# Seven block products for the first two up blocks of each MLP chunk in a two-layer encoder trunk

## The chip, the cores and the metric

The kernel runs on one core of a Trainium2 chip. The metric is the device time of one execution in microseconds (us). TensorE is called PE here, VectorE DVE, ScalarE ACT, GpSimd POOL and SyncE SP.

## What is computed

A trunk of two layers on 256 tokens of width 2048, all in float32. Each layer is a mixer and an MLP, both with a residual; the MLP's hidden width is 8192.

```python
h = rmsnorm(x, norm_mlp_w[layer])
x = x + sqrelu_mlp(h, mlp_w_up[layer], mlp_w_down[layer])

def sqrelu_mlp(h, w_up, w_down):
    u = jax.nn.relu(h @ w_up)
    return (u * u) @ w_down
```

Layer 0's mixer is retention beside a gated linear recurrence, layer 1's is windowed attention; each ends in an output projection of four column blocks.

## The kernel before

**Blocks.** The work is a row of 89 blocks (`BLOCKS`, numbered b from 0). A block is a product of the 256 tokens (two tiles of 128) with 512 columns of a weight matrix over K = 2048. It goes in 8 halves of K = 256. A weight half is 128x1024 numbers in SBUF (`raw`), and each number is split in two parts that PE takes at full precision: ACT writes `w_hi` (`cut_hi`, L733), DVE writes `w_lo` = raw - w_hi (`cut_lo`, L976). The left side is split the same way (`a_hi`, `a_lo`, `b_hi`, `b_lo`). PE then does three matmuls (hi by hi, lo by hi, hi by lo: L1399 to L1401) for each of two K tiles and two token tiles, 12 matmuls of 128x512 to a half.

**Steps, ring and lead.** Every engine runs through the same list of steps. `w_hi` and `w_lo` are a ring of four halves. At step k each of ACT and DVE first does the side work of that step (`post`), then cuts the half of step k + 4. A cut waits until PE has finished the step whose place in the ring it takes. So a pair of cuts can be at most four steps ahead, and what `post` does at step k stands in its engine's queue ahead of the cut of step k + 4. SP loads `raw` in units of two halves (1 MB); a unit's place is free once its second half is cut by DVE.

**The MLPs.** They start at block 16 (`MLP0`, layer 0) and 57 (`MLP1`, layer 1). Each has four chunks of 2048 hidden columns, and a chunk has four up blocks (up0 to up3) and four down blocks. Ahead of each MLP stand the four blocks of an output projection (res0 to res3). The blocks from up1 of one chunk to up0 of the next are the body of a hardware loop (`run_slots`).

**Pairs.** In the first three chunks the down blocks go in two pairs (`PAIRS0`, `PAIRS1`). In a pair, two blocks (L and R) share the first quarter of K: the 2 x 2 x 2 block products there are done as seven products instead of eight. DVE forms four sums of weight halves in place (`add_weights`, L987 to L994) and four sums of token blocks (`add_tokens`), and intermediate results are added to x from PSUM (`add_part`, L1003) while the pair runs. A product (P1 to P7, `product`, L1425 to L1427) has 6 matmuls, a half 12. The pair's 20 steps are

```python
PAIR_STEPS = [("P", 1), ("L", 2), ("P", 5), ("L", 3), ("P", 2), ("P", 6), ("P", 4), ("L", 4), ("P", 7),
              ("L", 5), ("P", 3), ("R", 2), ("R", 3), ("R", 4), ("R", 5), ("R", 6), ("R", 7), (None, 0),
              ("L", 6), ("L", 7)]
```

where ("L", 2) is the third half of block L and (None, 0) an empty step.

**Behind a block.** While PE is in block b, ACT and DVE treat block b - 1. For an up block ACT scales it with relu out of PSUM (`leave`, L783) and squares it (L788), DVE turns it in 16 instructions of 32 partitions each, four quadrants by four (`turn_quadrants`, L1219), ACT writes `b_hi` (L741) and DVE `b_lo` (L1029). For a res block DVE adds it to x (L1238), ACT sums squares for the next norm (`square_sums`, L753), DVE turns 16 pieces, and the result goes to `a_hi` (L743, L744) and `a_lo` (L1033). `late(b)` says by how many steps this is put off.

**What PE waits for at the start of an MLP.** The left side of an MLP's first blocks is what the res blocks left:

```python
if b in STATIONARY_STARTS:
    pe.wait_ge(turned_out, slot.count(N_TURNED, -1, INIT_HALVES))
```

`STATIONARY_STARTS` has MLP0 and MLP1 in it, before and after the change. With -1 the count takes in all blocks up to b - 2: up0's first matmul waits until DVE has written `a_lo` of res2. What res3 left is waited for later (before: at the first step of up1).

## Time and profile before

| what | value |
|---|---|
| median of 3 runs | 1995.06 us (1993.35 to 1995.22) |
| profiled execution, its own time | 1995.09 us |
| its span, first to last instruction | 1993.3 us |
| PE matmul busy | 1984.1 us, 100% |
| DVE busy | 1581.1 us, 79% |
| ACT busy | 1066.0 us, 53% |
| granted PE clock, mean | 0.999 |

The span is the time between the first and the last instruction that the profiler saw; the execution's own time is 1.8 us longer. Busy shares are means over the whole span. Where a row of the trace says "idle before <-X", the engine stood idle until X, which released it; a wait for several semaphores is put down to the last of them.

### The profile page before, as it was taken

The page shows a single profiled execution, that of the slowest core. Times are in us where ns is not written, and L with a number is a line of the kernel's source. Part 1 is how long each engine was busy: PE and PEld are TensorE (multiplying, and loading weights), DVE is VectorE, ACT ScalarE, POOL GpSimd, SP SyncE. Part 2 cuts the span into 40 slices and gives each one's busy share as a digit, 9 for nine tenths or more (in the row PEclk, how much of TensorE's full clock was granted, in tenths as well). Part 3 has the DMA queues.
Part 4 walks back from the last instruction along what each step waited for, and adds up shares of the span by engine and source line. Part 5 has one row for each costly group of instructions (what it writes and reads, how often), then busy time and mean ns, then how long its engine had stood idle before and what let it go on. Part 6 is the DMA issues. An engine that isn't in the chain of part 4 may idle for free.

```text
span 1993.3 us, 25055 instructions
## 1 busy us (share of the span) xinstructions
PE 1984.1 (100%) x9089; PEld 1638.8 (82%) x9089; DVE 1581.1 (79%) x2190; ACT 1066.0 (53%) x1402; POOL 45.1 (2%) x55
## 2 busy tenths in 40 slices
PE   9999999999999999999999999999999999999998
PEld 7888888888888888888888878888888888888887
DVE  6777678989769868976889887989858876985875
...
PEclk9999999999999999999999999999999999999999
...
GB/s 306 177 182 205 181 165 203 202 172 192 217 199 170 168 249 182 184 206 190 211 190 186 174 154 165 182 197 152 197 247 191 188 206 189 148 218 226 187 205 112
DMA packets 191758, 382.50 MB, mean 192 GB/s; under 512 B 6328, under 2 KB 7616, under 8 KB 191552
## 3 DMA queue, kind: packets, MB, share of 16 engines
...
## 4 chain that ended last, share of the span: by engine, by line
PE 98%; DVE 1%; issue 0%; ACT 0%; DMA 0%; ACTq 0%
PE acc L1399 26%; PE acc L1400 26%; PE acc L1401 26%; PE bank L1399 3%; PE bank L1400 3%; PE bank L1401 3%; PE acc L1426 1%; PE acc L1425 1%; PE acc L1427 1%; DVE area L1219 1%; PE bank L1427 1%; PE bank L1425 1%; PE bank L1426 1%; PE bank L1515 0%; PE bank L1592 0%; PE bank L1616 0%
## 5 line engine op out<-in xcount | busy, mean ns | idle before, releaser
L976 DVE TENSOR_TENSOR w_lo<-raw,w_hi 128x1024 fp32r<-128x1024 f32 x744 | 899.8, 1223 | 354.4 <-ACT w_hi L733 350.1
L733 ACT ACTIVATE w_hi<-raw 128x1024 fp32r<-128x1024 f32 x744 | 777.2, 1059 | 716.7 <-PE acc L1401 562.4
L1399 PE MATMUL acc<-w_hi,a_hi 128*128 128x512 f32 x1552 | 607.1, 391 | 0.0
L1401 PE MATMUL acc<-w_hi,a_lo 128*128 128x512 f32 x1552 | 604.1, 389 | 0.0
L1400 PE MATMUL acc<-w_lo,a_hi 128*128 128x512 f32 x1552 | 604.0, 389 | 0.0
L1399 PEld LDWEIGHTS acc<-w_hi,a_hi 128*128 128x128 f32 x1552 | 291.5, 188 | 61.2 <-issue 0.9
L1401 PEld LDWEIGHTS acc<-w_hi,a_lo 128*128 128x128 f32 x1552 | 291.4, 188 | 60.8
L1400 PEld LDWEIGHTS acc<-w_lo,a_hi 128*128 128x128 f32 x1552 | 291.4, 188 | 59.9
L1399 PE MATMUL acc<-w_hi,b_hi 128*128 128x512 f32 x784 | 305.7, 390 | 0.0
L1400 PE MATMUL acc<-w_lo,b_hi 128*128 128x512 f32 x784 | 305.3, 389 | 0.0
L1401 PE MATMUL acc<-w_hi,b_lo 128*128 128x512 f32 x784 | 305.0, 389 | 0.0
L1219 DVE STREAM_TRANSPOSE turn<-stage 32x256 f32<-32x256 f32 x512 | 223.0, 436 | 7.8
L1399 PEld LDWEIGHTS acc<-w_hi,b_hi 128*128 128x128 f32 x784 | 147.2, 188 | 32.2 <-issue 0.9
L1401 PEld LDWEIGHTS acc<-w_hi,b_lo 128*128 128x128 f32 x784 | 147.2, 188 | 30.7
L1400 PEld LDWEIGHTS acc<-w_lo,b_hi 128*128 128x128 f32 x784 | 147.2, 188 | 30.2
L1400 PE MATMUL bank<-w_lo,b_hi 128*128 128x512 f32 x288 | 112.5, 391 | 0.0
L1399 PE MATMUL bank<-w_hi,b_hi 128*128 128x512 f32 x288 | 112.5, 391 | 0.0
L1401 PE MATMUL bank<-w_hi,b_lo 128*128 128x512 f32 x288 | 112.3, 390 | 0.0
L741 ACT ACTIVATE b_hi<-turn 128x512 fp32r<-128x512 f32 x64 | 37.0, 625 | 112.5 <-DVE turn L1219 112.5
L1219 DVE STREAM_TRANSPOSE turn<-x 32x256 f32<-32x256 f32 x192 | 83.6, 435 | 2.9
L1399 PEld LDWEIGHTS bank<-w_hi,b_hi 128*128 128x128 f32 x288 | 54.0, 188 | 12.1
L1401 PEld LDWEIGHTS bank<-w_hi,b_lo 128*128 128x128 f32 x288 | 54.1, 188 | 11.7
(240 smaller groups left out, 1296.8 us busy)
## 6 DMA issues: line engine op xcount, KB each, us to landing
raw<-in_mlp_w_up SPq DMA_DIRECT2D x128, 1024.0 KB, 5.4
raw<-in_mlp_w_down SPq DMA_DIRECT2D x128, 1024.0 KB, 5.1
...
```

Source lines behind the costliest of these rows:

```text
L733: nc.scalar.activation(w_hi[:, ring(b, h)], raw[:, q, 2 * e:2 * e + 2, :], ACT.Copy).then_inc(hi_ready, 2 if what == ("R", HALVES - 1) else 1)
L741: nc.scalar.activation(hi[:, kt:kt + 2, :], src, ACT.Copy).then_inc(turned_hi, 1)
L976: nc.vector.tensor_tensor(w_lo[:, ring(b, h)], raw[:, q, 2 * e:2 * e + 2, :], w_hi[:, ring(b, h)].bitcast(F32), ALU.subtract).then_inc(lo_ ...
L1219: ins = nc.vector.transpose(dst[f * QUAD:(f + 1) * QUAD, :, :, a, :], src[a * QUAD:(a + 1) * QUAD, :, :, f, :])
L1399: nc.tensor.matmul(a, xh, wh, start=first, stop=False, skip_group_check=joins)
L1400: nc.tensor.matmul(a, xh, wl, start=False, stop=False, skip_group_check=joins)
L1401: ins = nc.tensor.matmul(a, xl, wh, start=False, stop=last, skip_group_check=joins)
L1425: nc.tensor.matmul(a, xh, wh, start=first, stop=False, skip_group_check=True)
L1426: nc.tensor.matmul(a, xh, wl, start=False, stop=False, skip_group_check=True)
L1427: ins = nc.tensor.matmul(a, xl, wh, start=False, stop=False, skip_group_check=True)
```

## The change

**Up pairs.** The first two up blocks of each of the four chunks (`UP0`, `UP1`) become a pair with seven products, in both layers: eight new pairs beside the twelve of down blocks. The first 13 steps (`MIXED`) are those of a down pair; then come L6, L7, the empty step and R4 to R7, so that the left block (up0, in PSUM `bank`) ends first. An up block has no x to be added to, so `add_part` copies the intermediate results to two tiles of their own (`part_l`, `part_r`), and `sum_pair` adds the end of each block to them. The token sums of an MLP's input are formed once (`add_up_tokens`, two blocks ahead of the MLP) and kept in `s_up`; ACT and DVE split them into `s_hi`, `s_lo` anew ahead of each up pair (`up_tokens`, `up_tokens_rest`).

**ACT carries pieces.** For up1, up2 and up3 of every chunk ACT no longer squares 128x512 twice: it squares in 16 instructions of 32x256, each of which reads one quadrant of partitions and writes to another (`squares`), and DVE turns the whole in 4 instructions of 128x256 (`turn_shifted`). up0 is squared in two and turned in 16 as before. The three blocks res1, res2 and res3 ahead of each MLP go the same way, with a copy in place of a square (`move_res`). Tables (`SQUARES_...`, `RES_AT`, `RES_MOVED_AT`) give the number of pieces at each step. In front of an MLP the square sums of res3 and the root are put off to steps 11 and 13 of up0 (`LAST_SUMS_AT`).

**PE's waits.** The wait for what res3 left stands now at L6 of the first up pair of each MLP; the wait for res2 at its first matmul is as before. P5 of an up pair waits for `s_lo` (`up_lo`). An output bank is given by a table (`ACC_OF`, `LEFT`).

The core of the diff:

```diff
-QUADRANTS_PAIR = {6: 4, 7: 4, 8: 4, 9: 4}
+QUADRANTS_UP = {3: 4, 4: 4, 6: 4, 7: 4}
+SQUARES_UP0 = {2: 2}
+SQUARES_UP1 = {1: 2, 2: 4, 3: 2, 4: 4, 5: 4}
+SQUARES_AT = {0: 4, 1: 6, 2: 6}
+SQUARES_PAIR = {3: 2, 4: 2, 5: 2, 6: 2, 7: 2, 8: 2, 9: 2, 10: 2}
+RES_AT = {2: 1, 3: 3, 4: 1, 5: 1, 6: 1, 7: 4, 8: 1, 9: 4}
+RES_MOVED_AT = {1: 2, 2: 4, 3: 4, 4: 4, 5: 2}
+LAST_SUMS_AT = 11
...
+UP0 = {m + PERIOD * c for m in (MLP0, MLP1) for c in range(CHUNKS)}
+UP1 = {b + 1 for b in UP0}
+DOWN0 = {m + PERIOD * c + COLS + 2 * n for m in (MLP0, MLP1) for c in range(PAIR_CHUNKS) for n in range(2)}
+DOWN1 = {b + 1 for b in DOWN0}
+PAIRS0, PAIRS1 = UP0 | DOWN0, UP1 | DOWN1
...
+MIXED = [("P", 1), ("L", 2), ("P", 5), ("L", 3), ("P", 2), ("P", 6), ("P", 4), ("L", 4), ("P", 7),
+         ("L", 5), ("P", 3), ("R", 2), ("R", 3)]
+DOWN_STEPS = MIXED + [("R", 4), ("R", 5), ("R", 6), ("R", 7), (None, 0), ("L", 6), ("L", 7)]
+UP_STEPS = MIXED + [("L", 6), ("L", 7), (None, 0), ("R", 4), ("R", 5), ("R", 6), ("R", 7)]
+STEP_OF = {what: k for k, what in enumerate(MIXED)}
+DOWN_UNITS = [("L", 0), ("R", 0), ("L", 1), ("L", 2), ("R", 1), ("R", 2), ("R", 3), ("L", 3)]
+UP_UNITS = [("L", 0), ("R", 0), ("L", 1), ("L", 2), ("R", 1), ("L", 3), ("R", 2), ("R", 3)]
...
+LEFT = {side_block(b, "L"): (b in DOWN0 and b not in FIRST_PAIRS) for b in PAIRS0}
...
+    if b + 1 in FIRST_PAIRS or b + 1 in (MLP0, MLP1):
         return 1
     if b in PAIRS1 and b + 1 in PAIRS0:
         return STEP_OF["R", 3]
+    if b in UP0 | UP1:
+        return 1
...
+def squares_at(b):
+
+    if before_mlp(b):
+        return RES_AT
+    if moved_by_act(b):
+        return {k + late(b): n for k, n in RES_MOVED_AT.items()}
+    if b in UP0 | UP1:
+        return SQUARES_UP0 if b in UP0 else SQUARES_UP1
+    return SQUARES_PAIR if b + 1 in FIRST_PAIRS else {k + late(b): n for k, n in SQUARES_AT.items()}
+
+
+def before_mlp(b):
+
+    return b + 1 in (MLP0, MLP1)
+
+
+def moved_by_act(b):
+
+    return any(m - COLS < b < m for m in (MLP0, MLP1))
...
+        return max(squares_at(b)) + 1
+    if kind == "up":
+        return max(QUADRANTS_UP) + 1 if b in UP0 else max(squares_at(b)) + 2
+    return max(quadrants_at(kind, b)) + 1 if kind in BY_QUADRANT else TURN_AT[kind] + 1 + late(b)
+
+
+def turn_at(kind, b):
+
+    return out_at(kind, b) - (kind == "up")
...
+        shifted = take(QUADRANTS, TT * NB // QUADRANTS).rearrange("p a (t k c) -> p a t k c", t=TT, k=COLS)
+        s_sum = take(4, 2, P)
+        s_up = take(4, 2, P)
+        part_l = take(TT, NB)
+        part_r = take(TT, NB)
...
+            def squares(slot, k):
+
+                b = slot.b - 1
+                at = squares_at(b)
+                if k not in at:
+                    return
+                if k == min(at):
+                    act.wait_ge(evac_act, slot.count(N_EVAC_ACT, 0))
+                if b in UP0:
                     for tt in range(TT):
-                        act.wait_ge(evac_act, slot.count(N_EVAC_ACT, -1, tt + 1))
-                        nc.scalar.activation(stage[:, tt, :], stage[:, tt, :], ACT.Square).then_inc(squared, 1)
+                        ins = nc.scalar.activation(part_l[:, tt, :], part_l[:, tt, :], ACT.Square)
+                    ins.then_inc(squared, 1)
+                    return
+                src = up_stage(b).rearrange("p t (k f c) -> p t k f c", k=COLS, f=QUADRANTS)
+                done = sum(n for tick, n in at.items() if tick < k)
+                for n in range(done, done + at[k]):
+                    a, f = divmod(n, QUADRANTS)
+                    ins = nc.scalar.activation(shifted[f * QUAD:(f + 1) * QUAD, a], src[a * QUAD:(a + 1) * QUAD, :, :, f, :],
+                                               ACT.Square)
+                if k == max(at):
+                    ins.then_inc(squared, 1)
+
+            def move_res(slot, k, j):
+
+                b = slot.b - 1
+                at = squares_at(b)
+                if k not in at:
+                    return
+                if k == min(at):
+                    act.wait_ge(evac_dve, slot.count(N_EVAC_DVE, 0))
+                src = x[:, :, j * NB:(j + 1) * NB].rearrange("p t (k f c) -> p t k f c", k=COLS, f=QUADRANTS)
+                done = sum(n for tick, n in at.items() if tick < k)
+                for n in range(done, done + at[k]):
+                    a, f = divmod(n, QUADRANTS)
+                    ins = nc.scalar.activation(shifted[f * QUAD:(f + 1) * QUAD, a], src[a * QUAD:(a + 1) * QUAD, :, :, f, :],
+                                               ACT.Copy)
+                if k == max(at):
+                    ins.then_inc(res_moved, 1)
...
+            def up_tokens(slot):
+
+                act.wait_ge(up_added, 1 if slot.b < MLP1 - 1 else 2)
+                if slot.b in DOWN0:
+                    act.wait_ge(half_used, slot.halves(STEP_OF["P", 3] + 1))
+                nc.scalar.activation(s_hi[:, :, :, :], s_up[:, :, :, :], ACT.Copy).then_inc(up_hi, 1)
...
+                if slot.b - 2 in UP0 | UP1:
+                    behind(Slot(slot.b - 1, slot.i), NSTEP[slot.b - 1] + k)
+                behind(slot, k)
...
+                        if b in UP0:
+                            ins = nc.vector.tensor_copy((part_l, part_r)[side][:, tt, :], accumulator(right, src))
+                        else:
+                            j = BLOCKS[b + side][1]
+                            xs = x[:, tt, j * NB:(j + 1) * NB]
+                            ins = nc.vector.tensor_tensor(xs, xs, accumulator(right, src), ALU.add)
+                        ins.then_inc(part_added, 1)
...
+            def sum_pair(slot, b):
+
+                part = up_stage(b)
+                dve.wait_ge(part_added, slot.pairs(4, 4, pair_of(b)[0]))
+                for tt in range(TT):
+                    nc.vector.tensor_tensor(part[:, tt, :], part[:, tt, :], accumulator(b, tt),
+                                            ALU.add).then_inc(pair_summed, 1)
...
+            def add_up_tokens(slot):
+
+                whole = part_l.rearrange("p t n -> p (t n)").rearrange("p (k s) -> p k s", k=4)
+                dve.wait_ge(turned_out, slot.count(N_TURNED, -1, INIT_HALVES))
+                link(nc.vector.tensor_tensor(whole, a_hi[:, 0:4, :].bitcast(F32), a_lo[:, 0:4, :].bitcast(F32), ALU.add))
+                (a11, a21), (a12, a22) = token_pieces(
+                    whole.rearrange("p (m k) (t s) -> p m t k s", m=2, t=TT))
+                s1, s2, s3, s4 = (s_up[:, n] for n in range(4))
+                link(nc.vector.tensor_tensor(s1, a21, a22, ALU.add))
+                nc.vector.tensor_tensor(s3, a11, a21, ALU.subtract)
+                link(nc.vector.tensor_tensor(s2, s1, a11, ALU.subtract))
+                nc.vector.tensor_tensor(s4, a12, s2, ALU.subtract).then_inc(up_added, 1)
...
+            def turn_shifted(slot, k, kind):
+
+                b = slot.b - 1
+                if b in UP0 or k != turn_at(kind, b):
+                    return
+                dve.wait_ge(turned_out, slot.count(N_TURNED, -1, INIT_HALVES))
+                if kind == "up":
+                    dve.wait_ge(squared, slot.count(N_SQUARED, 0))
+                else:
+                    dve.wait_ge(res_moved, sum(moved_by_act(n) for n in range(b + 1)))
+                dst = turn.rearrange("p m (k t a c) -> p t (m k) a c", k=2, t=TT, a=QUADRANTS)
+                for a in range(QUADRANTS):
+                    ins = nc.vector.transpose(dst[:, :, :, a, :], shifted[:, a])
+                ins.then_inc(turned, 2)
...
+                if p == 5 and b in UP0:
+                    pe.wait_ge(up_lo, slot.ups(1))
...
-                    if b in FIRST_PAIRS and k == LAST_TURNED_AT:
+                    if (b in FIRST_PAIRS and what == ("R", 6)) or (b in (MLP0, MLP1) and what == ("L", 6)):
```

Three places show how the instructions move. The first is DVE's queue from the last step of res2's block to P2 of the first up pair of layer 1 (the sums and turns that follow are of res2; `raw<-raw` is a sum of weight halves, `area<-acc` a copy to `part_l`). Before:

```order
L1238 TENSOR_TENSOR x<-x,acc 128x512 x2
L976 TENSOR_TENSOR w_lo<-raw,w_hi 128x1024
L1219 STREAM_TRANSPOSE turn<-x 32x2x4x32 x4
L976 TENSOR_TENSOR w_lo<-raw,w_hi 128x1024
L1219 STREAM_TRANSPOSE turn<-x 32x2x4x32 x6
L976 TENSOR_TENSOR w_lo<-raw,w_hi 128x1024
L1219 STREAM_TRANSPOSE turn<-x 32x2x4x32 x6
L976 TENSOR_TENSOR w_lo<-raw,w_hi 128x1024
L1033 SCALAR_TENSOR_TENSOR a_lo<-turn,vecs,a_hi 128x256 x4
L976 TENSOR_TENSOR w_lo<-raw,w_hi 128x1024 x4
```

and in the changed kernel, from the cuts of res3's last halves on:

```order
L1142 TENSOR_TENSOR w_lo<-raw,w_hi 128x1024 x3
L1153 TENSOR_TENSOR raw<-raw 128x1024
L1142 TENSOR_TENSOR w_lo<-raw,w_hi 128x1024
L1157 TENSOR_TENSOR raw<-raw 128x1024
L1440 STREAM_TRANSPOSE turn<-area 128x2x4x32 x4
L1237 SCALAR_TENSOR_TENSOR a_lo<-turn,vecs,a_hi 128x256 x4
L1142 TENSOR_TENSOR w_lo<-raw,w_hi 128x1024
L1155 TENSOR_TENSOR raw<-raw 128x1024
L1142 TENSOR_TENSOR w_lo<-raw,w_hi 128x1024
L1172 COPY area<-acc 128x512
L1142 TENSOR_TENSOR w_lo<-raw,w_hi 128x1024
L1160 TENSOR_TENSOR raw<-raw 128x1024
```

Res2's turn and `a_lo` now stand behind the cuts of P1 and L2 and behind two sums of weights; before, the turn stood spread over steps 1 to 3 of res3's block, and `a_lo` ahead of the cut of up0's first half.

The second is ACT's queue in the first up pair of layer 1, from the cut of P6 to the cut of L6 (`area<-x` is a piece of res3 that is carried):

```order
L932 ACTIVATE area<-x 32x256
L840 ACTIVATE w_hi<-raw 128x1024
L932 ACTIVATE area<-x 32x256 x3
L840 ACTIVATE w_hi<-raw 128x1024
L932 ACTIVATE area<-x 32x256
L840 ACTIVATE w_hi<-raw 128x1024
L932 ACTIVATE area<-x 32x256
L840 ACTIVATE w_hi<-raw 128x1024
L932 ACTIVATE area<-x 32x256
L840 ACTIVATE w_hi<-raw 128x1024
L932 ACTIVATE area<-x 32x256 x4
L840 ACTIVATE w_hi<-raw 128x1024
```

These cuts are those of P4, L4, P7, L5, P3 and R2; one more piece, the cut of R3, four pieces and the cut of L6 follow. Before, ACT had no piece to carry here, only cuts and two square sums.

The third is PE at L6 of the same pair:

```order
L1633 MATMUL acc<-w_hi,a_hi 128x512
L1634 MATMUL acc<-w_lo,a_hi 128x512
L1635 MATMUL acc<-w_hi,a_lo 128x512
L1633 MATMUL bank<-w_hi,a_hi 128x512 [waits lo_ready,turned_out]
L1634 MATMUL bank<-w_lo,a_hi 128x512
```

The first `bank` matmul of L6 is the one that now waits for what res3 left.

## Rows read from the trace of the kernel before

**Rows 1.** The page: span, busy time, slices of PE's granted clock

```profile
span 1993.3 us, 25055 instructions
PE 1984.1 (100%) x9089; PEld 1638.8 (82%) x9089; DVE 1581.1 (79%) x2190; ACT 1066.0 (53%) x1402; POOL 45.1 (2%) x55
...
PEclk9999999999999999999999999999999999999999
```

**Rows 2.** Waits: engine and line, what it waited for, us, times, longest

```profile
ACT w_hi L733 <- PE acc L1401: 562.4, 369, 4.3
DVE w_lo L976 <- ACT w_hi L733: 350.1, 261, 4.1
...
PEld acc L1399 <- DVE w_lo L976: 0.3, 2, 0.2
```

**Rows 3.** Busy time by stretch: us, each engine (instructions), PEclk

```profile
500.00:600.00 100.00, 100.00 (x441) 82.50 (x440) 67.58 (x75) 45.23 (x47) 0.00 (x0) 1.00 0.60 202
```

**Rows 4.** Groups by form: line, shapes, count, busy us, mean ns, idle before

```profile
L976 DVE TENSOR_TENSOR w_lo<-raw,w_hi 128x1024 fp32r<-128x1024 f32 x744 | 899.8, 1223 | 354.4 <-ACT w_hi L733 350.1
L1268 DVE COPY area<-bank 128x512 f32<-128x512 f32 x12 | 7.7, 683 | 0.0
L1162 DVE MEMSET bank<- 64x512 f32 x4 | 1.9, 485 | 0.6 <-DVE b_lo L1157 0.5
L1287 DVE MEMSET junk<- 128x512 f32 x1 | 0.5, 485 | 0.9 <-PEq L1723 0.9
L733 ACT ACTIVATE w_hi<-raw 128x1024 fp32r<-128x1024 f32 x744 | 777.2, 1059 | 716.7 <-PE acc L1401 562.4 <-DMA raw<-in_mlp_w_down 56.4 <-PE bank L1401 40.3
L788 ACT ACTIVATE stage<-stage 128x512 f32<-128x512 f32 x64 | 36.7, 626 | 0.0
L808 ACT ACTIVATE area<-area 128x256 f32<-128x256 f32 x8 | 3.3, 418 | 1.9 <-DVE area L1110 1.8
```

**Rows 5.** Timeline of DVE in layer 0's first chunk, second down pair

```profile
523.25 1.22 DVE L976 TENSOR_TENSOR w_lo<-raw,w_hi 128x1024 fp32r<-128x1024 f32 x1
524.38 0.68 DVE L1003 TENSOR_TENSOR x<-x,acc 128x512 f32<-128x512 f32 x1
524.98 3.49 DVE L976 TENSOR_TENSOR w_lo<-raw,w_hi 128x1024 fp32r<-128x1024 f32 x3
...
528.99 2.35 DVE L976 TENSOR_TENSOR w_lo<-raw,w_hi 128x1024 fp32r<-128x1024 f32 x2
```

**Rows 6.** Timeline of PE there, at the start of P4

```profile
526.39 0.40 PE L1425 MATMUL bank<-w_hi,b_hi 128*128 128x512 f32 x1
```

**Rows 7.** Timeline of ACT there, at the cuts of L5 and R4

```profile
526.59 1.06 ACT L733 ACTIVATE w_hi<-raw 128x1024 fp32r<-128x1024 f32 x1 [0.18 <-PE acc L1427]
...
536.69 1.06 ACT L733 ACTIVATE w_hi<-raw 128x1024 fp32r<-128x1024 f32 x1 [3.12 <-DMA raw<-in_mlp_w_down]
```

**Rows 8.** Timeline of DVE in res3's block of layer 1, res2's turn

```profile
1287.99 2.69 DVE L1219 STREAM_TRANSPOSE turn<-x 32x256 f32<-32x256 f32 x6
1290.71 1.22 DVE L976 TENSOR_TENSOR w_lo<-raw,w_hi 128x1024 fp32r<-128x1024 f32 x1
1291.86 1.66 DVE L1033 SCALAR_TENSOR_TENSOR a_lo<-turn,vecs,a_hi 128x256 fp32r<-128x256 f32 x4
```

**Rows 9.** Timeline of ACT there

```profile
1290.71 0.51 ACT L743 ACTIVATE a_hi<-turn,vecs 128x256 fp32r<-128x256 f32 x1 [4.12 <-DVE turn L1219]
1291.13 0.49 ACT L744 ACTIVATE a_hi<-turn,vecs 128x256 fp32r<-128x256 f32 x1
...
1292.33 1.04 ACT L733 ACTIVATE w_hi<-raw 128x1024 fp32r<-128x1024 f32 x1
```

**Rows 10.** Timeline of PE there, first matmul of up0

```profile
1296.21 0.39 PE L1399 MATMUL acc<-w_hi,a_hi 128*128 128x512 f32 x1
```

**Rows 11.** The chain in order of time: start, us, what (pairs of 128x512 matmuls)

```profile
8.52 0.85 PE acc L1458 x2
...
11.12 0.46 PE acc L1458 x2
```

More of the change, by code:

```diff
@@ L125, with pair_of, unit_free, side_block @@
 SUM_COUNT = {5: 1, 7: 2, 6: 3, 4: 4}
-LAST_TURNED_AT = STEP_OF["R", 6]
+def pair_of(b):
+    first = b if b in PAIRS0 else b - 1
+    steps, units = (UP_STEPS, UP_UNITS) if first in UP0 else (DOWN_STEPS, DOWN_UNITS)
+    return first, steps, steps.index((None, 0)), units
+def unit_free(b, n):
+    _, steps, _, units = pair_of(b)
+    if n < 2:
+        return STEP_OF["P", 4 if n == 0 else 3] + 1
+    side, g = units[n]
+    return steps.index((side, 2 * g + 1)) + 1
+def side_block(b, side):
+    first = pair_of(b)[0]
+    return first + (side == ("R" if first in UP0 else "L"))
+LEFT = {side_block(b, "L"): (b in DOWN0 and b not in FIRST_PAIRS) for b in PAIRS0}
 WOVEN = ({MIX_OUT0, QKV0, ATT_OUT0}
          | {m + COLS * n for m in (MLP0, MLP1) for n in range(2 * CHUNKS)}) - PAIRS0
-NSTEP = [PAIR_SPLIT if b in PAIRS0 else len(PAIR_STEPS) - PAIR_SPLIT if b in PAIRS1 else HALVES
+NSTEP = [pair_of(b)[2] if b in PAIRS0 else len(pair_of(b)[1]) - pair_of(b)[2] if b in PAIRS1 else HALVES
          for b in range(NBLK)]
 STEP0 = [sum(NSTEP[:b]) for b in range(NBLK + 1)]
+def banks_of_blocks():
+    out, last = [], 1
+    for b in range(NBLK):
+        if b not in LEFT and not (b in DOWN0 and b not in FIRST_PAIRS):
+            last = 1 - last
+        out.append(last)
+    return out
+ACC_OF = banks_of_blocks()
 def ring(b, k):
@@ L148, in pair_step, with counts @@
 def pair_step(b, k):
-    if b in PAIRS0:
-        return PAIR_STEPS[k]
-    if b in PAIRS1:
-        return PAIR_STEPS[PAIR_SPLIT + k]
-    return None
+    if b not in PAIRS0 | PAIRS1:
+        return None
+    _, steps, split, _ = pair_of(b)
+    return steps[k + (split if b in PAIRS1 else 0)]
+def counts(b, k):
+    return 2 if b in PAIRS0 and k == NSTEP[b] - 1 else 1
 def weight_at(b, k):
@@ L162, in weight_at @@
     side, h = what
-    first = b if b in PAIRS0 else b - 1
+    first, _, _, units = pair_of(b)
     if side == "P":
@@ L240 @@
 SUMS_AT = {1: 0, 2: 1, 4: 2, 5: 3}
+N_PAIR_SUMS = [TT * sum(p < b for p in UP0 | UP1) for b in range(NBLK + 1)]
 N_EVAC_ACT = total(BY_ACT, TT)
@@ L272, in pairs, with ups @@
     def pairs(self, per, n, b=None):
-        return self.plus(per * sum(p < (self.b if b is None else b) for p in PAIRS0) + n, 2 * per)
+        return self.plus(per * sum(p < (self.b if b is None else b) for p in PAIRS0) + n, 3 * per)
+    def ups(self, n):
+        return self.plus(sum(p < self.b for p in UP0) + n, 1)
     def chunks(self, per, n):
@@ L762, in leave @@
                 b = slot.b - 1
-                act.wait_ge(half_used, slot.halves(late(b)))
+                if b not in UP0 | UP1:
+                    act.wait_ge(half_used, slot.halves(late(b)))
                 if b > 0 and BLOCKS[b - 1][0] in DIRECT:
@@ L1194, in turn_quadrants @@
             def turn_quadrants(slot, k, kind, j):
-                at = {tick + late(slot.b - 1): n for tick, n in quadrants_at(kind, slot.b - 1).items()}
+                at = quadrants_at(kind, slot.b - 1)
                 if k not in at:
@@ L1228, in post, with behind @@
             def post(slot, k):
+                if slot.b < 1:
+                    return
+                if slot.b - 2 in UP0 | UP1:
+                    behind(Slot(slot.b - 1, slot.i), NSTEP[slot.b - 1] + k)
+                behind(slot, k)
+                if slot.b in PAIRS0:
+                    add_part(slot, k)
+                if slot.b - 2 + COLS in FIRST_PAIRS and k == 5:
+                    dve.wait_ge(tokens_added, slot.chunks(4, 4))
+                if slot.b - 3 + COLS in FIRST_PAIRS and k == 2:
+                    tokens_rest(slot)
+                if slot.b + 2 in (MLP0, MLP1) and k == 3:
+                    add_up_tokens(slot)
+                if (slot.b + 1 in (MLP0, MLP1) and k == 2) or (slot.b in DOWN0 - FIRST_PAIRS and k == STEP_OF["R", 3] + 1):
+                    up_tokens_rest(slot)
+            def behind(slot, k):
                 b = slot.b - 1
-                if b < 0:
-                    return
                 kind, j = BLOCKS[b]
@@ L1386, in products @@
                     side, h = what
-                    b = slot.b + (side == "L") - (slot.b in PAIRS1)
-                    begins = what == PAIR_STEPS[1]
+                    b = side_block(slot.b, side)
+                    begins = what == MIXED[1]
                 joins = what is not None
```

144 lines of the change are left out of this document (79 added, 65 removed).

## The prediction, made before the changed kernel ran

> **What bounds the kernel now.** I read the page first. PE is busy for 1984.1 of 1993.3 us, and its granted clock is at the upper level, 2.4 GHz, in every slice [rows 1]. A busy PE need not be a PE at its peak, so the list of waits comes next: PE waited 0.3 us in all for halves that DVE had not cut, and the two engines that feed it wait for it or for each other: ACT 562.4 us for PE to free a place in the ring, DVE 350.1 us for ACT [rows 2]. PE sets the time, and nothing but fewer or shorter matmuls can shorten it. A stretch in the MLP gives the price of one: 441 matmuls in 100 us, 0.2268 us each [rows 3]. A half (12) takes 2.72 us, a product (6) 1.36.
>
> **What is removed.** A pair has 7 products of 6 matmuls where 4 halves of 12 stood: 42 instead of 48. With 8 new pairs that is 48 matmuls x 0.2268 = **10.9 us**. All of it lies on the path, as long as the other two engines keep up. If they always did, the profiled execution of 1995.09 us would become 1984.2. (It lies 0.03 us off the median of the runs, so the sum is made against it and holds for both.)
>
> **What is added, on the mean.** Over a chunk of 171 us DVE gets 3 more cuts (1.22 each), 4 sums of weights at the same size, 4 copies of 0.68, 4 additions of 0.68 and one more split of token sums (1.22): 15.2 us [rows 4, 5]. It loses 48 quadrant turns (0.45 from one to the next [rows 8]) and gets 12 whole ones. Whole turns of 128x256 do not occur before. Between bounds of 0.45 (a 64x512 and a 128x512 memset both take 485 ns [rows 4], so partitions cost nothing) and 4 x 0.45 = 1.8 (four quadrants one after another) I take 0.45, by the memsets: DVE saves 48 x 0.45 - 12 x 0.45 = 16.2 us, and its load stays where it was. ACT gets 3 cuts (1.06) and 48 pieces of 32x256. The nearest rows are 128x256 at 418 ns and 128x512 at 626 [rows 4]; I take 0.418, or 0.33 from start to start, since ACT's instructions overlap by 0.09 (0.51 long, 0.42 apart [rows 9]), and keep 0.626 as the upper bound. Six squares go, so ACT grows by some 20 us in 171. Neither becomes the bound on the mean.
>
> The Trainium skill (VectorE: DVE Perf Modes, "The three transpose paths") says that DVE turns each 32x32 block by itself in a grid of four by four. By this a whole turn is four quadrants side by side, and costs what the memset rows suggest.
>
> **Where up pairs stand like down pairs.** The tight place of a pair is where products follow one another. In the second down pair DVE's cut for P4 ends at 524.98 + 1.22 = 526.20 [rows 5] and PE starts P4 at 526.39 [rows 6]: 0.19 us to spare, in all six such pairs. Up pairs of chunks two to four follow a down pair in the same way; DVE's queue there is the same instruction by instruction, with copies for additions, and the new split (1.22) stands behind R3, in steps of 2.72. SP's loads follow in the same order with the same waits, except that L3's unit takes the place of R2's; POOL has no part in it. I cost the six at nothing. If the cover of 0.19 fails by 0.5 us in each, that is 3 us. Going down the steps of up1 to up3 with the prices above, the worst place is ACT at up3's steps 0 to 2: up2's two scaled copies (0.6 each), 16 pieces (5.5) and 3 cuts (2.9) are 9.6 us in 8.2. A pair of cuts that starts as early as the ring lets it is ready 3 x 2.72 - 0.2 - 1.1 - 1.2 = 5.7 us ahead, so nothing of this reaches PE.
>
> **Where they do not: the start of each MLP.** Take T = 0 as the moment at which PE could start P1 of the first up pair. Ring rule: ACT may start the cut of L2 when PE ends step 5 of res3, 0.2 us after (PE starts P4 at 526.39 and ACT 526.59 [rows 6, 7]): at -5.44 + 0.2 = -5.2. DVE's cut starts 1.1 later, at -4.1. From there its queue runs without a gap: the cut and a sum, 1.13 each from start to start [rows 5], to -1.9; res2's four turns, to -0.1; then `a_lo`, which waits for ACT's `a_hi`. Two of those take 0.95, two more end at 1.7, and the last two `a_lo` 0.85 after [rows 8, 9]: 2.6 in all, to 2.5. PE's first matmul waits for res2's `a_lo`. Before, this was ready at 1293.52, 2.7 us ahead of 1296.21 [rows 8, 10]. So **PE starts P1 2.5 us late**.
>
> Then DVE does the cuts of P5, L3, P2, two sums and a copy (5 x 1.13 + 0.6), and adds res3 to x (2 x 0.6): to 10.0. ACT's first piece of res3 waits for that. Up to the cut of P3, ACT has 7 pieces and 5 cuts: 7 x 0.33 + 5 x 0.97 + some 0.4 = 7.6, to 17.6; DVE cuts P3 behind L5, to 19.0. Now the load of L3's unit goes out, since its place in `raw` is free only then. In the down pair ACT's cut of the unit at the same step starts 5.35 us after that cut (528.99 + 2.35 to 536.69, waiting for the DMA [rows 5, 7]). So ACT's cut of L6 starts at 24.4. DVE cuts L6 (1.1 + 1.13), and only then turns res3 (1.8) and writes `a_lo` (2.6): 31.0. PE wants L6 after 42 + 72 = 114 matmuls, at 25.9. **It is 5.2 us late in all**, 2.5 of it at P1 and 2.7 at L6. The stalls between are smaller and covered by the first.
>
> That is layer 0. In layer 1 `late` puts res1's turn off by a step, to step 7 of res2's block, right ahead of res3's block, in whose first steps ACT has `s_hi`, 2 pieces and the square sums beside its cuts (4.4 us in a step of 2.72). ACT is then still some 0.9 us behind when the cut of L2 could start: **6.1 us**. Together 11.3, with a gain of 10.9: **+0.4 us, 1995.5 us**. The price of a late piece is uncertain by 1 us and that of the DMA too, so 1.5 for each MLP: this case by itself spans 1992.5 to 1998.5.
>
> **Rivals.**
>
> *The waits are hidden (faster).* For: the trace shows a queue that comes out 0.19 us ahead in six places, so my two sums could be late by errors that all point one way; the whole of the L6 term hangs on a DMA (2 us of it) and on pieces that no row shows. Against: the P1 term has no free price in it. With P1's wait but no L6 wait it is 1984.2 + 5.9 = 1990; with neither 1984.2. Chance 0.30.
>
> *A piece costs what 128x512 does (slower).* The pieces read with runs of 32 numbers and cross partitions, which no ACT row does. At 0.626 each, 4 pieces and a cut make 3.2 us in steps of 2.72 ahead of the MLP, so res2's turn comes 2.2 later, and 7 pieces up to P3 add 1.5: 3.7 for each MLP, 2003 us. It decides from 0.1 us more a piece, where the loss passes 14.9 us. Chance 0.08.
>
> *PE's clock falls at the waits (slower).* At 8.52 two matmuls take 0.85, at 11.12 two take 0.46 [rows 11]: the lower level, 1.2 GHz, beside the upper, when PE had hardly begun. If each of four waits brought back such a stretch (some 3 us, so 7 matmuls at 0.2 more), that is 1.4 x 4 = 5.7: 2001. Against: pauses of 2.5 us do not occur in the trace. Chance 0.05. The Trainium skill (TensorE: Matmul & The Clock Gate, section "HAM oscillation — how this bites in real kernels") says that idle gaps of PE bring the throttle back; no row here shows it.
>
> *The six tight places fail too (slower).* 3 us on top of 1995.5 is 1998.5; with 1 us each 2001.5. Chance 0.05.
>
> *The change doesn't do what it says.* Its queue has 750 matmuls in a chunk for 756 before, so this is out.
>
> **How the numbers follow.** The main case has 0.52. About 4 us (0.2%) is what a measurement can tell from no change: faster is below 1991.1, slower above 1999.1. Faster is the first rival (0.30) with a trace of the main case: 0.31. Slower is the others' upper ends: 0.14. The rest, 0.55, is no difference. The range takes in the main case, the first rival down to half of its gain, and the lower ends of the slower ones: 1986.5 to 2001.
>
> **What would show it.** Per layer a wait of PE for `a_lo` of 2 to 4 us at the first product, and another of 2 to 3 us at the first `bank` matmul of L6, beside a wait of ACT for a DMA; 0 elsewhere; pieces at 0.42, whole turns at 0.44. If PE waits at neither place and the time is 1984, my reading of the queues is wrong. If it waits in later chunks, the comparison with down pairs is.

## The result: slower than before, and the profile after

The changed kernel takes 2005.45 us (median of 6 runs, 2004.6 to 2007.3), the kernel before 1995.14 beside it (6 runs, 1993.35 to 1995.6): ratio 1.0055, interval 1.0042 to 1.0068. The prediction was 1995.5 with a range up to 2001; the time lies 10 us above the one and outside the other.

The page of the changed kernel, answering to [rows 1]: the span is 10.8 us longer, PE has its 48 matmuls less, ACT works 209 us more and DVE 52 less.

```profile
span 2004.1 us, 25374 instructions
PE 1981.9 (99%) x9041; PEld 1631.7 (81%) x9041; DVE 1529.1 (76%) x1968; ACT 1275.2 (64%) x1866; POOL 45.1 (2%) x55
```

The list of waits answers to [rows 2], where PE had 0.3 us for a cut:

```profile
DVE w_lo L1142 <- ACT w_hi L840: 413.4, 305, 3.0
ACT w_hi L840 <- PE acc L1635: 333.1, 214, 4.3
...
PE acc L1661 <- DVE a_lo L1237: 7.2, 1, 7.2
...
PE acc L1661 <- issue: 4.2, 1, 4.2
PE bank L1633 <- DVE a_lo L1237: 1.9, 2, 1.1
```

L1661 is the first matmul of each triple of a product, and `bank` at L1633 here that of L6. PE stands twice at P1, 4.2 us in layer 0 and 7.2 in layer 1, and twice at L6, 0.8 and 1.1, and nowhere else for longer than before. (The 4.2 are put down to "issue"; the rows below show `a_lo` as the last to come there too.)

To see all of it, take from the time between the first and the last block matmul the number of block matmuls x 0.2268. What is left is 54.2 us before and 76.0 after (most of it the mixers' smaller matmuls, the same in both): +21.8. With the gain of 10.9 taken off, 10.9 stays, which is the difference of the spans (10.8) within 0.1. The 21.8 are: 4.4 + 7.3 at P1 (from start to start, less one matmul: 385.54 to 390.13 and 1300.38 to 1307.94), 1.0 + 1.3 at L6, 2.8 + 1.4 in matmuls behind P1 at the lower clock, 8 x 0.33 = 2.6 in the pairs beside their matmuls' price, and 1.0 spread over small ones. Busy time by stretch (PE, PEld, DVE, ACT, POOL, then the granted clock and the DMA's share and GB/s) shows both P1 places:

```profile
380.00:390.00 10.00, 5.93 (x27) 4.57 (x25) 7.62 (x12) 5.85 (x11) 0.00 (x0) 0.96 0.33 106
390.00:400.00 10.00, 9.87 (x31) 7.89 (x32) 9.25 (x11) 4.67 (x7) 0.00 (x0) 0.70 0.00 0
400.00:410.00 10.00, 10.00 (x45) 8.14 (x44) 6.87 (x8) 9.37 (x16) 0.00 (x0) 1.00 0.38 113
...
1298.00:1308.00 10.00, 2.83 (x14) 2.03 (x12) 7.74 (x13) 5.85 (x11) 0.00 (x0) 0.80 0.32 105
1308.00:1318.00 10.00, 10.00 (x38) 8.09 (x39) 9.97 (x11) 5.28 (x8) 0.00 (x0) 0.86 0.00 0
```

Where 45 matmuls fit into 10 us at full clock, 31 and 38 fit behind the waits. The clock is back by 396 and by 1311.

Why is P1 late? ACT in res3's block of layer 0. L932 are the pieces of res2, L860 the square sums, L1002 `s_hi`:

```profile
367.95 1.04 ACT L1002 ACTIVATE s_hi<-area 128x1024 fp32r<-128x1024 f32 x1
369.70 0.85 ACT L932 ACTIVATE area<-x 32x256 f32<-32x256 f32 x2 [0.71 <-DVE x L1473]
...
371.95 1.05 ACT L840 ACTIVATE w_hi<-raw 128x1024 fp32r<-128x1024 f32 x1
373.02 1.70 ACT L932 ACTIVATE area<-x 32x256 f32<-32x256 f32 x4
374.73 1.06 ACT L840 ACTIVATE w_hi<-raw 128x1024 fp32r<-128x1024 f32 x1
375.82 1.69 ACT L932 ACTIVATE area<-x 32x256 f32<-32x256 f32 x4
...
382.26 1.06 ACT L840 ACTIVATE w_hi<-raw 128x1024 fp32r<-128x1024 f32 x1
387.40 0.51 ACT L850 ACTIVATE a_hi<-turn,vecs 128x256 fp32r<-128x256 f32 x1 [4.08 <-DVE turn L1440]
```

Four pieces take 1.70 us, 0.43 each: unlike the `a_hi` of [rows 9] they do not overlap. Four pieces and a cut take 374.73 to 377.52, 2.80 us, where PE's step has 2.72. ACT enters the block late and has no step in which to catch up. The first `a_hi` of res0, res1 and res2, each at the same step of its block, stand at 340.86, 363.42 and 387.40, so ACT's rounds are 22.6 and 24.0 us long, where PE's block is 8 x 2.72 = 21.77 us (run 12 returns to this):

```profile
340.86 0.51 ACT L850 ACTIVATE a_hi<-turn,vecs 128x256 fp32r<-128x256 f32 x1 [2.79 <-DVE turn L1423]
...
363.42 0.51 ACT L850 ACTIVATE a_hi<-turn,vecs 128x256 fp32r<-128x256 f32 x1 [2.63 <-DVE turn L1440]
```

The cut at 382.26 is that of L2; PE was ready for P1 at 385.77, so it comes 3.5 ahead, not 5.2. DVE behind it stands idle once, for the 0.97 us in which ACT scales `a_hi`; `a_lo` is done at 388.35 + 1.68 = 390.03, and PE starts at 390.13:

```profile
382.55 1.22 DVE L1153 TENSOR_TENSOR raw<-raw 128x1024 f32<-128x1024 f32 x1
383.68 1.22 DVE L1142 TENSOR_TENSOR w_lo<-raw,w_hi 128x1024 fp32r<-128x1024 f32 x1
384.82 1.22 DVE L1157 TENSOR_TENSOR raw<-raw 128x1024 f32<-128x1024 f32 x1
385.95 1.42 DVE L1440 STREAM_TRANSPOSE turn<-area 128x256 f32<-128x256 f32 x4
388.35 1.68 DVE L1237 SCALAR_TENSOR_TENSOR a_lo<-turn,vecs,a_hi 128x256 fp32r<-128x256 f32 x4 [0.97 <-ACT a_hi L851]
```

### The profile page after: what moved, and what is told of

The parts are those of the page before. It is cut to its first block, busy times and chain, and to the rows that moved or that the text cites. A ratio compares the mean times of both kernels' runs of the same rounds, so it can differ in the third digit from the quotient of the medians.

```text
span 2004.1 us, 25374 instructions
## 1 busy us (share of the span) xinstructions
PE 1981.9 (99%) x9041; PEld 1631.7 (81%) x9041; DVE 1529.1 (76%) x1968; ACT 1275.2 (64%) x1866; POOL 45.1 (2%) x55
## 4 chain that ended last, share of the span: by engine, by line
PE 93%; DVE 3%; ACT 2%; issue 1%; DMA 1%; ACTq 0%; SPq 0%
PE acc L1633 21%; PE acc L1634 21%; PE acc L1635 21%; PE bank L1633 5%; PE bank L1634 5%; PE bank L1635 5%; PE acc L1661 2%; PE acc L1662 2%; PE acc L1663 2%; ACT w_hi L840 1%; DVE w_lo L1142 1%; PE bank L1663 1%; PE bank L1661 1%; PE bank L1662 1%; ACT area L932 1%
## 5 line engine op out<-in xcount | busy, mean ns | idle before, releaser
L1633 PE MATMUL acc<-w_hi,a_hi 128*128 128x512 f32 x1232 | 482.8, 392 | 0.0
L1634 PE MATMUL acc<-w_lo,a_hi 128*128 128x512 f32 x1232 | 479.7, 389 | 0.0
L1635 PE MATMUL acc<-w_hi,a_lo 128*128 128x512 f32 x1232 | 479.6, 389 | 0.0
L1633 PE MATMUL acc<-w_hi,b_hi 128*128 128x512 f32 x784 | 306.1, 390 | 0.0
L1633 PEld LDWEIGHTS acc<-w_hi,a_hi 128*128 128x128 f32 x1232 | 231.4, 188 | 49.2 <-issue 0.9
L1635 PEld LDWEIGHTS acc<-w_hi,a_lo 128*128 128x128 f32 x1232 | 231.2, 188 | 48.4
L1634 PEld LDWEIGHTS acc<-w_lo,a_hi 128*128 128x128 f32 x1232 | 231.3, 188 | 47.5
L1633 PEld LDWEIGHTS acc<-w_hi,b_hi 128*128 128x128 f32 x784 | 147.1, 188 | 32.8 <-issue 2.2
L1633 PE MATMUL bank<-w_hi,b_hi 128*128 128x512 f32 x288 | 112.6, 391 | 0.0
L915 ACT ACTIVATE area<-stage 32x256 f32<-32x256 f32 x256 | 106.3, 415 | 3.9
L1633 PE MATMUL bank<-w_hi,a_hi 128*128 128x512 f32 x192 | 76.0, 396 | 1.9 <-DVE a_lo L1237 1.9
L1634 PE MATMUL bank<-w_lo,a_hi 128*128 128x512 f32 x192 | 75.6, 394 | 0.0
L1635 PE MATMUL bank<-w_hi,a_lo 128*128 128x512 f32 x192 | 75.4, 393 | 0.0
L1633 PEld LDWEIGHTS bank<-w_hi,b_hi 128*128 128x128 f32 x288 | 54.0, 188 | 12.4
```

The costliest lines, as they stand in the source:

```text
L915: ins = nc.scalar.activation(shifted[f * QUAD:(f + 1) * QUAD, a], src[a * QUAD:(a + 1) * QUAD, :, :, f, :], ACT.Square)
L1633: nc.tensor.matmul(a, xh, wh, start=first, stop=False, skip_group_check=joins)
L1634: nc.tensor.matmul(a, xh, wl, start=False, stop=False, skip_group_check=joins)
L1635: ins = nc.tensor.matmul(a, xl, wh, start=False, stop=last, skip_group_check=joins)
```

## The experiments

All times stand beside runs of the kernel before on the same chip (medians 1993.45 to 1995.17). The start of a run varies by up to 2 us (PE begins its second block at 32.2 to 34.4 us), so spans of single executions are compared only through the stretches named.

**1. PE's wait for res2 moved from P1 to L4.**

```diff
-pe.wait_ge(turned_out, slot.count(N_TURNED, -1, INIT_HALVES))
+pe.wait_ge(turned_out, slot.count(N_TURNED, -2 if b in (MLP0, MLP1) else -1, INIT_HALVES))
...
+if b in (MLP0, MLP1) and what == ("L", 4):
+    pe.wait_ge(turned_out, slot.count(N_TURNED, -1, INIT_HALVES))
```

> PE's wait for the third residual block (K tiles 8 to 11) is moved from P1 to L4, the first step that reads these tiles, six steps later; nothing else changes. Theory (the late turn of the third block at P1 is the loss): the waits of 4.4 and 7.3 us go, and with them the 2.9 + 1.4 us of matmuls at the half clock, 16.0 us in all; layer 1 keeps 1 to 2 us because its cuts are themselves late there. 1990 to 1993 us, the granted clock at 1.0 throughout. Rival A (the clock falls whatever PE waits for, by the product steps themselves): only the 11.7 us of waits go, 1994 to 1996, with a stretch at 0.5 still there. Rival B (the fourth block at L6 is late by as much once PE is early): the waits come back at L6, 2001 or more.

2008.59 us, ratio 1.007 (1.0056 to 1.0084): no gain at all, the theory falls. PE starts P1 at once and then waits for cuts (at L3, P6 and L4), and at L6:

```profile
PE acc L1661 <- DVE w_lo L1142: 5.6, 3, 3.4
PE bank L1633 <- DVE a_lo L1237: 4.4, 2, 2.3
PE bank L1633 <- DVE w_lo L1142: 2.8, 5, 0.6
```

What PE saved at P1 it had given back by L6. The wait was where the lateness of two other engines was paid, not what made it.

**2. res1 and res2 turned by DVE again** (`moved_by_act` true for res3 alone, wait at P1).

```diff
-    return any(m - COLS < b < m for m in (MLP0, MLP1))
+    return before_mlp(b)
```

> Second and third residual block turned by DVE in 16 quadrants again, as before the change; ACT moves only the fourth, whose turn lies beside the first up pair. PE's wait stays at P1. Theory (ACT's pieces have a pitch of 0.43 us, so 4 pieces and a cut take 2.80 us against a step of 2.72, and ACT, late at the start of the block, never catches up): both P1 waits nearly go and the clock stays at 1.0; 16 us less than the changed kernel, 1988.5 to 1991. Rival (DVE, with the weight sums beside the quadrants, is what is late at P1): the waits stay at over 3 us each and the time at 2002 or more.

2001.67 us, ratio 1.0038 (1.0024 to 1.0051). 3.8 us less, not 16. P1 starts on time in both layers, but DVE is now full beside the pair, and PE waits at P6, P4, L4 and, by 2.3 and 2.9 us, at L6. In front of the MLPs it stands for cuts too, where the token sums (S sums) stand in DVE's queue beside quadrants: 0.9 us in layer 0, at the last step of res2's block, and 2.3 in layer 1, at that step and the next. DVE from 386 to 397, full to the last tenth:

```profile
386.00:397.00 11.00, 10.19 (x44) 7.90 (x44) 11.00 (x13) 5.24 (x8) 0.00 (x0) 1.00 0.00 0
```

**3. PE's wait filled with matmuls that are thrown away** (P1 writes over them). It shows the clock apart from the wait.

```diff
+if b in (MLP0, MLP1):
+    pe.wait_ge(lo_ready, slot.halves(1))
+    for _ in range(18 if b == MLP0 else 31):
+        nc.tensor.matmul(accumulator(side_block(b, "R"), 1), a_hi[:, 0, 0:P], w_hi[:, ring(b, 0), 0, :],
+                         start=True, stop=True, skip_group_check=True)
```

> The changed kernel, but ahead of its wait at P1 PE runs matmuls whose product is thrown away (P1 overwrites it): 18 in layer 0 (18 x 0.2268 = 4.1 us), 31 in layer 1 (7.0 us). The waits stay as long as they are, but PE is busy in them. Theory (the clock falls because PE stands idle): no stretch at 0.5, 2.9 + 1.4 = 4.3 us less than the changed kernel, 2001 (2000 to 2002). Rival (the fall comes from something else in this place, such as the many one-tile product steps): the stretches at 0.5 stay and so does the time, 2005 to 2006.

2015.3 us, ratio 1.0109 (1.0093 to 1.0124). The clock does what the theory said; the stretch behind P1 stays at 1.00, where it was 0.70:

```profile
390.00:400.00 10.00, 10.00 (x45) 8.13 (x45) 9.06 (x11) 6.11 (x9) 0.00 (x0) 1.00 0.01 1
```

So the lower clock at P1 comes from PE standing still. The time does not follow. L6 now waits 2.5 us in each layer in place of 1, as in run 1, and half-clock matmuls follow there. And two stops appear that had not been there, one at each jump back of layer 1's loop, for nothing that the trace shows:

```profile
1517.01 0.58 PE L1633 MATMUL acc<-w_hi,a_hi 128*128 128x512 f32 x1 [2.24 <-issue]
1517.38 0.63 PE L1634 MATMUL acc<-w_lo,a_hi 128*128 128x512 f32 x1
1517.81 0.63 PE L1635 MATMUL acc<-w_hi,a_lo 128*128 128x512 f32 x1
```

Added up from start to start, L6 and the slow matmuls behind it cost 6.1 us more than in the changed kernel and the two stops 7.8, against 4.3 that the clock at P1 gives back: +9.6, and the medians differ by 9.9.

**4. Run 3 with 27 filling matmuls in layer 1.**

> As the filled wait, with 27 thrown-away matmuls in layer 1 in place of 31. In the run with 31 the clock stayed at 1.0 at P1 in both layers, but PE stood 2.2 us at each of the two jumps back of layer 1's loop (1514 and 1690 us), with half-clock matmuls behind each. Theory (the stops come of where the loop's instructions lie, which the number of instructions ahead of it shifts): no stops of 2 us there, 6 to 8 us less, 2006 to 2009, which would be the time of the changed kernel or a little over it: what the clock gives at P1 is waited for again at L6. Rival (the stops come of work that was shifted in time): the stops stay, 2013 to 2016.

2014.11 us, ratio 1.0105 (1.009 to 1.0121): the two stops stay, 2.4 and 2.5 us, so the number of instructions ahead of the loop was not shown to matter. What makes them is open.

**5. Run 1 with res2's pieces at 2, 3, 3, 3, 3, 2 a step.**

> As the kernel with the wait at L4, and the 16 pieces of the third residual block at 2, 3, 3, 3, 3, 2 a step in place of 2, 4, 4, 4, 2: three pieces and a cut take 3 x 0.43 + 1.09 = 2.38 us, under the step of 2.72, four take 2.80. Theory (the pitch of 0.43 makes ACT late for the first cuts of the pair): 0.5 to 2 us less than with the wait at L4 alone, all of it in layer 1, 1989 to 1991. Rival (the cuts of the pair are late for DVE's sake): the same as with the wait at L4 alone within 0.5 us.

2002.19 us, ratio 1.004 (1.0026 to 1.0054): 6.4 us less than run 1, more than expected, and in layer 0 too. Without a step of four pieces DVE's cuts for P1 and L2 of layer 0 end 4.4 and 3.4 us ahead of PE. What stays are waits for cuts at L3 to L4 (3.6 us in layer 0, and 6.6 in layer 1 with half-clock matmuls behind the longest, 4.1 us at L3) and waits at L6 (2.2 and 2.5).

**6. The turn of res3 one step earlier** (run 5, `RES_AT` = {2: 1, 3: 2, 4: 1, 5: 1, 6: 2, 7: 4, 8: 5}).

> As the kernel with the wait at L4 and the spread pieces (2002.2 us), and beside the first pair of each MLP the pieces of the fourth residual block end one step earlier (1, 2, 1, 1, 2, 4, 5 at steps 2 to 8 in place of 1, 3, 1, 1, 1, 4, 1, 4 at steps 2 to 9), so that DVE turns it before it cuts the halves of L6. Theory (what is left is the work of ACT and DVE beside the first pair: the chain last pieces, cut, turn, scaled copies ends 2.4 and 2.8 us after PE has come to L6): 1.6 to 2.4 us less in each layer, 1997 to 1999; the wait for a cut at L3 to L4 (about 4 us in each layer) stays, as DVE is busy without a break there. Rival (the L6 wait follows PE's arrival, whatever stands before the turn): 2001.5 to 2003.

2001.68 us, ratio 1.0035 (1.0022 to 1.0049): the same as run 5. L6 waits as long, but for its cut instead of for `a_lo`: ACT's scaled copies now stand ahead of that cut.

**7. Only DVE's turn ahead of the cut** (run 6, scaled copies and `a_lo` a step later).

```diff
-        return max(squares_at(b)) + 1
+        return max(squares_at(b)) + 1 + before_mlp(b)
...
-    return out_at(kind, b) - (kind == "up")
+    return out_at(kind, b) - (kind == "up" or before_mlp(b))
```

> As the kernel with the early turn (pieces over by step 8), but only DVE's turn of the fourth residual block stands ahead of the cuts of L6; ACT's scaled copies and DVE's a_lo stand behind them. Theory (the wait at L6 is the length of the chain pieces, turn, scaled copies, cut, in whatever order it is longest): the turn then lies beside ACT's cut, the chain is 1.4 to 2.2 us shorter, L6 waits 0.5 to 1.2 us in place of 2.6 in each layer, 1998 to 2000. Rival (the chain starts later as well, and PE is waited for): L6 still waits over 2 us, 2001 to 2003.

1997.58 us, ratio 1.002 (1.0011 to 1.0029). L6 waits 0.9 us in layer 0 and 0.2 in layer 1, where run 6 had over 2 in each, as expected. The 4.1 in the first line is the wait for a cut at L3 of layer 1, which stays:

```profile
PE bank L1633 <- DVE w_lo L1142: 5.3, 3, 4.1
...
PE bank L1633 <- DVE a_lo L1237: 1.1, 2, 0.9
```

The chain pieces, cut, turn, scaled copies goes to and fro between ACT and DVE; its length set the L6 wait. This is the best order found with eight up pairs, and still slower than before.

**8. DVE's work for res2 cut down** (run 5, one whole turn of four, `a_lo` on 32 tokens of 256; the rest of res2's part of the MLP's input stays stale, so the output is wrong).

> As the kernel with the wait at L4 and the spread pieces, but DVE's work for the third residual block beside the first pair is cut down: one of the four whole turns, and a_lo on 32 of 256 tokens; 3.1 us of DVE's work become about 0.9. Left out: the rest of this block's normalised activations (K tiles 8 to 11 of the MLP's input) stays stale. Theory (DVE, busy without a break from the start of the pair to P4, is what PE waits for at L3 to L4): those waits, 3.4 us in layer 0 and some 6 in layer 1, shrink by the 2.2 us taken away in each layer, the L6 wait stays at 2.4 to 2.8: 4.4 us less than 2002.2, 1997 to 1999. Rival (ACT's cuts are what is late): under 1 us less.

2001.86 us, ratio 1.0039 (1.0025 to 1.0052). Of the 4.4 us expected little comes: in the trace 0.7 less in layer 0 and 3.0 in layer 1, in the median 0.3. DVE is then busy for 9.10 of 11 us from 386 on, so its sum of work is not the whole cause. PE still waits at P6, P4 and L4, 2.2 us in layer 0; the cut of P6 stands behind a weight sum and the addition of res3 to x (L1474), which no other pair has there. That this order is what is left was not tried.

```profile
393.25 1.22 DVE L1160 TENSOR_TENSOR raw<-raw 128x1024 f32<-128x1024 f32 x1
394.38 1.28 DVE L1474 TENSOR_TENSOR x<-x,acc 128x512 f32<-128x512 f32 x2
395.58 1.22 DVE L1142 TENSOR_TENSOR w_lo<-raw,w_hi 128x1024 fp32r<-128x1024 f32 x1
```

**9 and 10. Up pairs in chunks 1 to 3 only**, the blocks in front of each MLP and the first chunk's order as before (loops from the second chunk on); in run 10 the S sums are also made three blocks into the MLP.

```diff
-UP0 = {m + PERIOD * c for m in (MLP0, MLP1) for c in range(CHUNKS)}
+UP0 = {m + PERIOD * c for m in (MLP0, MLP1) for c in range(1, CHUNKS)}
...
-    return any(m - COLS < b < m for m in (MLP0, MLP1))
+    return False
...
-if slot.b + 2 in (MLP0, MLP1) and k == 3:
+if slot.b - 3 in (MLP0, MLP1) and k == 2:
     add_up_tokens(slot)
```

> Up pairs by seven products only in chunks 1 to 3 of each MLP (6 pairs in place of 8); the first chunk's up blocks and the three residual blocks in front of each MLP are as in the kernel before, but the up blocks are turned by ACT's pieces and whole turns. Theory (each pair away from the start of an MLP gains 6 matmuls, 6 x 0.2268 = 1.36 us, and gives back about 0.3 in its product steps; the whole loss stands at the first pair of each MLP): 6 x 1.06 = 6.4 us less than the kernel before, ratio 0.9968; up to 2 us of it lost in layer 1, where DVE has 0.69 us to spare in front of the MLP and still makes the S sums (2.6 us) there: ratio 0.9968 to 0.998. Rival (all pairs are bound by DVE, whose cuts come only 0.19 us ahead of PE at P4, and gain nothing): within 0.1% of the kernel before, or slower.

1991.73 us, ratio 0.999 (0.9981 to 0.9999). In its trace PE waits 2.4 us for cuts, once in layer 0 and twice in layer 1, all beside the S sums in front of the MLP.

> As the kernel with pairs in chunks 1 to 3, and the S sums of the up pairs (5 instructions of DVE, 2.6 us) are made beside the fourth up block of the first chunk, not beside the third residual block. Theory: the full 6.4 us less than the kernel before, ratio 0.9968, no wait in front of either MLP. Rival (the sums had room where they stood): the same as with the sums in front of the MLP, within 0.5 us.

1988.0 us, ratio 0.9972 (0.9961 to 0.9983), 5.7 us less than before: faster than both kernels. PE waits nowhere in an MLP. 36 matmuls less are 8.2 us; the six pairs give back 6 x 0.33 = 2.0, so 6.2 was to be had. So away from the start of an MLP the change does what it should.

**11. Run 10 with ACT's pieces for res1, res2 and res3 in front of each MLP**, plain up block behind them.

> As the kernel with pairs in chunks 1 to 3 and the S sums moved (1988.0 us), and in front of each MLP ACT moves the second, third and fourth residual block in 32x256 pieces and DVE turns them whole, as in the changed kernel, but with the plain first up block behind them. Theory (the pieces in front of an MLP are harmless where the steps are 2.72 us and the first pair is not behind them: at most 0.1 us over a step in three steps of five): the same as without them within 1 us, 1987.5 to 1989. Rival (ACT falls behind by its pieces alone): a wait at the first up block of 1 us or more in each layer, 1990 to 1995.

2005.63 us, ratio 1.0057 (1.0043 to 1.007): 17.6 us more than run 10, by the pieces and what goes with them alone. This is the largest effect of the study, and I had expected none. What goes with them: the turns are whole, and `a_hi` and `a_lo` of each block stand at step 6 in place of 4, which by itself takes 2 x 2.72 = 5.4 us of their lead. Estimated from run 10, where res2's `a_hi` starts 6.8 us ahead of PE's first up block (376.99 to 383.82) and `a_lo` would end 2.6 after it, that alone makes res2 1.2 us late (5.4 + 2.6 - 6.8); no run moves the step without the pieces. PE waits at the start of both MLPs (2.9 and 5.9 us, with 1.7 and 2.2 at half clock behind) and at the step that reads res3's part (2.5 each): 17.7.

**12. Run 11 with PE's wait moved to the step that reads res2's part.**

> As the kernel with ACT's pieces in front of the plain first up block (2005.6 us), with PE's wait for the third residual block moved from the first step of that up block to its fifth, the first that reads K tiles 8 to 11. Theory (a plain up block leaves DVE and ACT room, so a late turn is hidden once PE asks for it late): both waits at the block's start (2.9 and 5.9 us) and the half-clock matmuls behind them (1.7 and 2.2 us) go, the two waits for the fourth block (2.5 us each) stay: 12.7 us less, 1993 (1992 to 1994.5). Rival (the wait comes back at the fifth step or at cuts, as it did in the pair): 1998 or more.

2006.42 us, ratio 1.006 (1.0046 to 1.0074): as in run 1 the wait moves and nothing is won. PE now stands at the second up block, 4.9 and 6.0 us. The wait for res2's part is gone in layer 0, but the lateness is paid at the next wait, the one for res3's part. The reason is in ACT's timeline, first `a_hi` of each block (res0 to res3, all at step 6), where PE's block takes 21.77 us:

```profile
339.21 0.51 ACT L855 ACTIVATE a_hi<-turn,vecs 128x256 fp32r<-128x256 f32 x1 [2.79 <-DVE turn L1428]
...
361.76 0.51 ACT L855 ACTIVATE a_hi<-turn,vecs 128x256 fp32r<-128x256 f32 x1 [2.63 <-DVE turn L1445]
...
384.30 0.51 ACT L855 ACTIVATE a_hi<-turn,vecs 128x256 fp32r<-128x256 f32 x1 [2.63 <-DVE turn L1445]
...
390.58 0.84 ACT L937 ACTIVATE area<-x 32x256 f32<-32x256 f32 x2 [1.73 <-DVE x L1478]
...
401.18 1.28 ACT L870 ACT_TABLE_LOAD   x1
...
408.20 0.51 ACT L855 ACTIVATE a_hi<-turn,vecs 128x256 fp32r<-128x256 f32 x1 [2.63 <-DVE turn L1445]
```

ACT takes 22.5, 22.5 and 23.9 us for a block (the third with a table load of 1.28 in it), and from 345 to the last of these `a_hi` it never waits for PE. It is busy for 17.4 us of the 22 from 364 to 386, which looks like room; but twice in a block it stands in its queue for DVE (2.6 us for the turn, 1.7 for the sum into x), and DVE, busy for 13.3 of 22, stands behind each of ACT's cuts. The pair of engines has a round longer than PE's, with neither of them full. In run 10, where DVE turns quadrants by itself, ACT comes round in 21.0 and 21.8 us (`a_hi` at 355.96, 376.99 and 398.75), so it keeps up, and stands in between for PE to free the ring:

```profile
373.14 1.06 ACT L845 ACTIVATE w_hi<-raw 128x1024 fp32r<-128x1024 f32 x1 [1.60 <-PE acc L1640]
376.99 0.51 ACT L855 ACTIVATE a_hi<-turn,vecs 128x256 fp32r<-128x256 f32 x1 [2.80 <-DVE turn L1428]
```

## Why the prediction was wrong, step by step

- **Gain 10.9 us**: right. PE's records are down by 48, and the spans close with it.
- **Six later pairs at nothing**: nearly. The cover of 0.19 us held in all of them, but a pair takes 0.33 us more than its matmuls at 0.2268 (some 0.04 a product step), which down pairs had shown before and my price of 1.36 left out: 2.6 us in eight.
- **P1 late by 2.5 and 3.4 us**: this step failed. It is 4.4 and 7.3. I took the start-to-start time of a piece as 0.33, from the overlap of the two-column copies of [rows 9]; it is 0.43. Over 16 pieces that is 1.6 us a block; taken off the 22.5 of run 12 it leaves 20.9, under PE's 21.77 (an estimate from these rows; no run has such pieces). With 0.43, "ACT may start the cut of L2 at -5.2" could not hold: ACT was not at the ring's edge but behind it, at -3.5 in layer 0 and -0.5 in layer 1 (where I had -4.3). What I summed behind that cut was right: 7.7 us to the end of `a_lo`, measured 7.8 in both layers, though the four turns took 1.42 and not 1.8. The prediction followed one engine's queue at a time from the ring rule and checked only that neither was full on the mean. It missed that ACT and DVE, each waiting in its queue for the other, take longer for a round than PE for its block of 21.77: 22.6 and 24.0 us in layer 0 of the changed kernel, 22.5 in run 12.
- **L6 late by 2.7 us more**: the place was right, and so was the wait for `a_lo` of res3 behind the cut of L6; 1.0 and 1.3 measured. PE, 5 us later at P1 and slower behind it, asked for L6 later. Without the P1 wait it is 2.2 to 2.9 (runs 1, 2, 5), and run 7 shows which chain sets it. Of the 2 us of DMA that I had in that chain only 0.6 were seen, so part of the term stood on a wait that hardly came.
- **The clock rival, chance 0.05**: came true in part, 2.8 + 1.4 = 4.2 us at P1, where I had 5.7 (1.4 x 4 is 5.6). I gave it little because no wait of 2.5 us stood in the trace of before, which is no evidence against it. The waits were then 4.2 and 7.2, but a stop of 2.2 in run 3 had half-clock matmuls behind it too, while waits of 2.2 and 2.5 us at L6 (layer 0 of run 5, run 11) had none. The Trainium skill (TensorE: Matmul & The Clock Gate, section "HAM oscillation — how this bites in real kernels") says that idle gaps of PE bring the throttle back; the trace agrees: 0.70 in the 10 us behind P1, 1.00 with the same wait filled (run 3).
- **The piece at 0.626**: no, it is 0.416. But its point "from 0.1 us more a piece" was well placed: 0.10 more, from 0.33 to 0.43, was enough.
- **The waits are hidden, 0.30**: fell. The turns and L6 were cheaper than I had, as this rival needed, but P1 was dearer by more.

In sum: 1984.2 + 11.7 (P1) + 2.3 (L6) + 4.2 (clock) + 2.6 (pairs) + 1.0 = 2006.0; the profiled execution took 2005.9 us.

Each of the two halves of the change at the start of an MLP is enough for the loss: the pieces without the first pair cost 17.6 us (run 11 against 10); the first pair with res1 and res2 turned by DVE costs 13.7 (run 2 against 10), where it should gain 2.1. Not all of the 13.7 is the pair's own: run 2 also has the S sums in front of the MLP, worth 3.7 (run 9 against 10), and pieces for res3; these were not taken apart. That moving PE's wait alone mends neither is shown (runs 1 and 12). Whether the first pair could gain with yet another order of DVE's queue there (the addition of res3 behind the cut of P6, say) was not tried.
